# State copies of a two-layer decoder step placed at other points of the program

**Trace summary.** How to read it: one execution, slowest core, us unless ns; L and a number is a source line. 1 busy time by engine, 2 the same in 40 slices (tenths; PEclk the granted TensorE clock), 3 DMA queues, 4 the chain that set the end, 5 groups by cost and what they waited for, 6 DMA issues and landing times.

```text
span 852.0 us, 13088 instructions
## 1 busy us (share of the span) xinstructions
PE 764.3 (90%) x5032; PEld 417.8 (49%) x5032; DVE 434.2 (51%) x981; ACT 246.6 (29%) x615; POOL 166.0 (19%) x204
## 2 busy tenths in 40 slices
PE   6989999989898898988889997999999999989596
PEld 4564444444454334433544654555655555554343
DVE  3224688899658988735242243225547335422104
ACT  5352233331115111213152332433321322332112
POOL 0616001122231233300020005302120112022000
PEclk9999899999899999999999999999999999999589
DMA  7676849699975868634185459936797559869941
GB/s 275 237 257 249 308 162 364 217 425 365 371 274 160 310 227 290 222 99 150 51 294 203 141 206 322 345 135 236 270 366 242 172 186 380 315 260 349 339 177 52
DMA packets 68358, 213.03 MB, mean 250 GB/s; under 512 B 5072, under 2 KB 28800, under 8 KB 62920
## 3 DMA queue, kind: packets, MB, share of 16 engines
q0 software_dynamic: 20864, 142.55, 45.8%
q1 hardware_dynamic: 47272, 69.53, 23.8%
q10 hardware_dynamic: 160, 0.11, 0.0%
HBM read 206.14 MB, written 64.68 MB: 318 GB/s over the span
## 4 chain that ended last, share of the span: by engine, by line
PE 71%; DMA 13%; DVE 7%; ACT 6%; issue 3%; DVEq 0%; ACTq 0%; POOL 0%; SPq 0%
PE psum L891 34%; PE psum L957 9%; PE psum L828 8%; DMA ring<-in_cmp_w 5%; PE psum L902 5%; DMA ring<-in_w_out_odd 4%; PE psum L880 3%; DMA ring<-in_cache_a_v,index 3%; PE psum L1012 2%; PE psum L1046 2%; PE psum L1300 1%; PE psum L1143 1%; PE psum L1225 1%; ACT Z L1470 1%; PE psum L1334 1%
## 5 line engine op out<-in xcount | busy, mean ns | idle before, releaser
L891 PE MATMUL psum<-ring,XB 128*128 128x512 f32 (+3 forms) x760 | 327.6, 584 | 11.7 <-DMA ring<-in_w_out_odd 9.2
L891 PEld LDWEIGHTS psum<-ring,XB 128*128 128x128 f32 x760 | 142.9, 193 | 167.6 <-issue 154.9
L957 PE MATMUL psum<-Z,ring 128*128 128x512 f32 x256 | 118.7, 609 | 5.5 <-DMA ring<-in_cmp_w 4.1
L957 PEld LDWEIGHTS psum<-Z,ring 128*128 128x128 f32 x256 | 47.2, 193 | 65.2 <-issue 60.8
L1914 DVE TENSOR_TENSOR RT<-Z,const 128x128 f32<-128x128 f32 (+6 forms) x43 | 11.5, 268 | 127.6 <-ACT Z L1560 114.8
L1560 ACT ACTIVATE Z<-psum,stat 128x512 f32<-128x512 f32 (+3 forms) x38 | 24.1, 635 | 180.2 <-PE psum L891 180.1
L902 PEld LDWEIGHTS psum<-ring,XB 128*8 128x8 f32 x1664 | 40.8, 90 | 18.4 <-issue 17.9
L902 PE MATMUL psum<-ring,XB 128*8 128x128 f32 (+3 forms) x1664 | 47.8, 267 | 1.7 <-ACTq L1541 1.4
L1714 ACT ACTIVATE SM<-SM,stat 128x128 f32<-128x128 f32 (+4 forms) x56 | 26.9, 480 | 76.9 <-DVE stat L2101 75.8
L1470 ACT COPY NW<-psum 128x512 f32<-128x512 f32 (+1 forms) x56 | 32.7, 584 | 46.1 <-PE psum L828 45.0
L2185 DVE MAX8 small<-KC 8x8 f32<-8x1025 f32 x32 | 38.9, 1217 | 1.5
(11 more groups left out here) (349 smaller groups left out, 935.0 us busy)
## 6 DMA issues: line engine op xcount, KB each, us to landing
ring<-in_w_in_odd SPq DMA_DIRECT2D x9, 2048.0 KB, 9.2
ring<-in_w_in_even SPq DMA_DIRECT2D x6, 2048.0 KB, 12.9
ring<-in_cmp_w SPq DMA_DIRECT2D x4, 2048.0 KB, 9.7
ring<-in_w_in_odd SPq DMA_DIRECT2D x8, 1024.0 KB, 8.6
out_s_d_k<-in_state_d_k POOLq DMA_DIRECT2D x8, 1022.0 KB
out_s_d_v<-in_state_d_v POOLq DMA_DIRECT2D x8, 1022.0 KB
ring<-in_w_out_even SPq DMA_DIRECT2D x2, 2048.0 KB, 13.8
ring<-in_cmp_w POOLq DMA_DIRECT2D x4, 1024.0 KB, 6.1
```

The source lines that it names most:

```text
L891: last = mm(out[:, 0:n], xT[:, k, t * 128:(t + 1) * 128], w[:, k * n:(k + 1) * n], start=k == 0, stop=k == KT - 1)
L957: last = mm(out[:, h * 512:(h + 1) * 512], w[:, (r % 16) * CH + h * 128:(r % 16) * CH + h * 128 + 128], rowsT[:, at:at + 512], start=r == ...
```

**Starting point.**

| What | Before |
|---|---|
| Median of 3 runs | 849.54 us (847.62 to 852.18) |
| Profiled execution, its own time | 853.85 us |
| Its span | 852.0 us |
| TensorE busy | 764.3 us (90%) |
| VectorE / ScalarE / GpSimd busy | 434.2 / 246.6 / 166.0 us |
| Queue q0 (GpSimd's) | 142.55 MB, 45.8% of 16 DMA engines' span |
| Queue q1 (SyncE's) | 69.53 MB, 23.8% |
| Chain that ended last | PE 71%, DMA 13%, DVE 7%, ACT 6% |

**Task.**

```python
kd_all = [jnp.concatenate([d_bufs[2 * g], kd[g]], axis=1) for g in range(n_g)]
vd_all = [jnp.concatenate([d_bufs[2 * g + 1], vd[g]], axis=1) for g in range(n_g)]
keep = lambda a, w: a[:, a.shape[1] - min(w, a.shape[1]):]
d_new = []
for g, (w, _) in enumerate(D_PAIRS):          # w = 128, 512, 2048
    d_new += [keep(kd_all[g], w), keep(vd_all[g], w)]
# keep(kw_all, C_WINDOW), keep(vw_all, C_WINDOW) likewise, C_WINDOW = 512
```

**Change tried.** Of the 64 copies 52 stay on GpSimd's queue and the last 12 go to SyncE's queue, behind layer 1's norm load. Behind the gathers of layer 0's keys (`ak5` to `ak7`) there is one copy each instead of two; behind `bv_0`, `bv_1` two each are new; behind each `dk` load there are two instead of one; behind `dv1` and `dv2` loads and behind the last item there are none (before, 8 and 8).

```diff
-        MOVED_AFTER = dict(ak=1, ck=1, cv=1, dk=1, wk=1, wv=2, dv0_0=2, dv0_1=2, dv1_0=2, dv1_1=2, ak0_0=0, ak0_1=0, rows1_2=4, dv2_0=2, dv2_1=2)
-        MOVED_AFTER.update({f"ak{b}_{half}": 2 for b in (5, 6, 7) for half in (0, 1)})
+        MOVED_AFTER = dict(ak=1, ck=1, cv=1, dk=1, wk=1, wv=2, ak0_0=0, ak0_1=0, rows1_2=4, bv_0=2, bv_1=2,
+                           dk0_0=2, dk0_1=2, dk2_0=2, dk2_1=2, dk1_0=2, dk1_1=2, dv0_0=2, dv0_1=2)
+        MOVED_BY_SP = 12
...
                 if name == "wout0_1":
                     sp.wait_ge(*marks["mixed", 0])
                     load_norm(NWP, "pre_norm", 1, "pre_in", 8)
+                    for dst, src in MOVES[len(MOVES) - MOVED_BY_SP:]:
+                        sp.dma_start(dst, src).then_inc(sem("moved_by_sp"), 16)
...
-            sp.wait_ge(sem("moved"), 16 * len(MOVES))
+            sp.wait_ge(sem("moved"), 16 * (len(MOVES) - MOVED_BY_SP))
+            sp.wait_ge(sem("moved_by_sp"), 16 * MOVED_BY_SP)
...
             pool.wait_ge(sem("index"), 3)
-            moves = list(MOVES)
+            moves = MOVES[0:len(MOVES) - MOVED_BY_SP]
```

**Forecast.** TensorE is busy nine tenths of the span, so its waits for transfers were taken to count. The terms 9.2 + 1.1 + 4.1 - 2 - 2 gave a gain of 10.4 us: 839 us expected, between 832 and 848.

**Outcome.** Run time went up by 0.9%.

The changed kernel is slower: 859.27 us against 852.75 us, medians of 22 runs each, a ratio of 1.009 (95% interval 1.0064 to 1.0116).

A forecast was written before the change was run, and what follows sets the result against it.

The forecast's parts named there:

- The output weights at the end land in time: Layer 1's output weights: 16 copies (14.3 MB) no longer run beside them, so the 9.2 us wait goes, plus 1.1 us.
- The first compression weights land in time: At the key gathers: six copies (some 5.4 MB, 15 us) go from in front of these weights, gaining 4.1 us.
- Six more copies behind the loads of layer 1's state keys cost 2 us: Behind the state keys: 2 us of loss allowed for the six copies more there.
- The copies at the layer change cost 2 us: From layer 0's output projection: 12 copies (10.7 MB, about 30 us) start in nearly empty engines; later loads cost 2 us.
- The strongest way to the other side: Copies hold up layer 0's last value gather, then layer 1's first weights, 8 us each; compression at VectorE's pace: 854 us.

**Why the prediction was wrong.**

The forecast was 839 us, 10 us faster than the 849.54 us known then; the kernel became slower by 0.9%, 859.27 against 852.75 us. The main cause: 12 state copies of 11.0 MB (10.7 MB in the prediction, which counts in KB of 1,024 bytes), put on SyncE's queue at the layer change, stand in the DMA engines when the last gather of layer 0's values is issued on GpSimd's queue. One half of this gather then took 26 us to land, where none of these gathers had taken over 8.3 us before, and TensorE stood still for 18.8 us. With the 12 copies left out the kernel took 838.38 us (0.979 of before); with the same copies in packets of 4 KB the wait was 4.4 us and the time 846.65 us (0.989 of before, four runs, interval 0.979 to 0.999).

- **The output weights at the end land in time: right.** Taking 16 copies away from beside them was to give back the wait of 9.2 us and 1.1 us of low clock. The wait is gone, and the profile of the changed kernel, 22.6 us behind the one of before just ahead of the output projection, is 11.1 us behind at the end: 11.5 us came back. With the 12 copies put back to that end by GpSimd, the wait was 11.8 us and the time 852.41 us, the same as before within its interval.
- **The first compression weights land in time: right.** 4.1 us were forecast for six copies taken away from in front of them. The same matmuls start 5.2 us later than before ahead of the wait and 0.9 us earlier behind it, so 6.1 us came back: the wait, and some 2 us because the matmuls after it were not slowed (3.67 us for eight, where they took 5.93).
- **Six more copies behind the loads of layer 1's state keys cost 2 us: too much.** The lag is 22.7 us before that stretch and 22.6 us behind it.
- **The copies at the layer change cost 2 us: this step failed.** The engines did have room there, 51 GB/s. But the term in the sum priced only the far end of the stretch, as weights that land somewhat later. What stood inside it was one gather of 1.05 MB, of 206 MB read in all, that TensorE needed 8.4 us after its issue and that can't be issued sooner, because TensorE frees its slot late. The cost measured is 21.2 us by the lag, from 1.5 us ahead of the gather's matmuls to 22.7 us behind the layer change: 18.8 us of waiting, and the low clock behind it. The granted clock was 0.50, the lower of its two levels, from 420 to 435 us, after TensorE had stood still from 415.2 us; 16 small matmuls behind the wait took 3.33 us instead of 1.91.
- **The strongest way to the other side named the right place, mis-sized.** It had the copies hold up this gather and then layer 1's first weights, by 8 us each, for 854 us; no working is given for the two 8 us. Its own terms make more than 854: 839.1 + 16 us, less the 2 us already counted, is 853.1 us, and 857 us if the 4.1 us of the compression weights are not gained either. The whole loss fell on the gather. With the copies held back until the gather had landed, it fell on the weights behind them instead: 19.3 us of waiting and 861.52 us.

What sets the size of the loss is the packets. The two queues take turns by packet: while both had work they moved 241 and 243 packets, of 23 KB and 3.8 KB on average, so the gather got 14% of the bytes. With the copies in packets of 4 KB the turns were 197 to 196, and the gather got 47%. The Trainium skill's page "DMA: Bandwidth & Descriptors", section "Queues, rings and completion order", states turns by packet; this trace agrees, and adds that the sizes of the packets then decide. The wait at the end before the change shows the same turns: from 790 to 800 us 107 packets of copies carried 2.77 MB and 111 packets of weights 0.23 MB.

The gains at both ends, 11.5 and 6.1 us, make 17.6 us, near the 2.1% (18 us) gained with the 12 copies left out. The loss of 21.2 us at the layer change outweighs them.

What stays open: the changed kernel's profile lost 2.4 us more between the compression weights and the gather, which no term here accounts for. Whether the 4.4 us of wait that remain with small packets can go too, and how the copies would do in small packets beside the output weights at the end, was not tried.

**What to carry to other kernels.**

An idle stretch in the DMA rate is room only if nothing on the critical path is issued within the time that the new transfers need to drain: list every load issued in that time, with its slack, on all queues. A bulk copy in large contiguous pieces starved a load in small packets on the other queue here, whichever of the two queues had the copy, so count packets, not bytes, when two queues meet. If the copy must stay there, cut its packets to the size of the load's, and make sure in the trace that the cut reached the packets.

**What the runs showed of the hardware.**

- Two queues with work at the same time moved equal numbers of packets, 241 to 243 at the layer change and 197 to 196 with small packets there, whatever the sizes.
- Packets of the copies were 23 KB on average (up to 65,536 bytes, which took about 3 us each), and cutting a copy into pieces of 8 to 9 KB that adjoin in memory left them at 24 KB; pieces of 4 KB in an order without neighbours gave packets of 4 KB.
- Small packets cost the copies little: from 394 to 432 us the 4 KB form moved 12.2 MB of copies and loads together (320 GB/s), and the large form 12.1 MB from 396 to 434 us (319 GB/s).
- A queue with 1 MB to fetch (the gather, 288 packets) was done in 6 to 8 us by itself; beside 11.0 MB in large packets it ended only with the last of them, 26 us after its issue. That the two ended together is a matter of counts: when the gather's 288 packets began, 266 packets of the copies were left.
